# One encoder layer on one core: twenty up blocks split to 16-bit halves within the short sequence's part, stored, and loaded in halves in the up stage; more dots early in it

## The chip, the core and the metric

The kernel runs on one core of one Trainium2 chip. The metric is the device time of one execution in microseconds (us), from the runs shown below; a profile of one further execution is read beside it. A core has five engines, each with its own queue of instructions taken in order: PE (matmuls, and PEld for its weight loads), DVE (vector work), ACT (activations, copies and casts), POOL (masks and DMA issues here) and SP (DMA issues only). They wait for each other through counting semaphores. DMAs are issued from the queues of SP, ACT and POOL and move on 16 shared DMA engines.

## The reference, cut to what matters

One layer of a bidirectional encoder is applied to two groups with shared weights: a prompt of 512 tokens (here sequence A, four tiles of 128) and a sample of 256 tokens (sequence B, two tiles).

```python
h    = rms_norm(x, norm_mix)
proj = h @ w_in                      # q, k, v, the recurrent mixer's q, k, v, o, and gates
att  = rms_norm(diff_attention(aq, ak, av), attn_gain)
mem  = mlstm_mixer(mq, mk, mv, mo, gates)         # forward and backward
x    = x + concat(att, mem) @ w_out
x    = x + peer(rms_norm(x, norm_ffn))            # see below
gate = sigmoid(rms_norm(x, norm_ple) @ ple_w_gate)
x    = x + (p @ ple_w_proj) * gate
return rms_norm(x, norm_final)

def peer(x):                          # 16384 experts of one neuron each
    q = x @ wq                        # 8 heads, 2 halves of 128
    s1, s2 = q_half @ subkeys         # 128 keys per half
    top 16 of each half, top 16 of their sums -> 128 experts per token, softmax g
    a   = x . u[expert]               # a dot product per token and expert
    return sum(gelu(a) * g * v[expert])
```

## The kernel before, in words

All fp32 products that matter are made from two 16-bit halves: a high half (a cast on ACT) and a low half (the difference, a subtraction on DVE), and three bf16 matmul passes (high by high, high by low, low by high).

**Order of the work.** Every engine's queue is written out by hand and goes: norms, then sequence B (project, mixing slots, attention, output projection, queries), then the same for sequence A, then the *up stage*, the *down stage* and a tail (the p and final norms). B's weights are read raw, split on ACT and DVE (`cast_w`, lines 1174 and 1177; `split_w`, lines 1555 and 1559) and stored to DRAM in halves for A.

**Mixing slots of B.** `mixing_slots("B")` has 6 slots. In a slot PE does a projection group (L811) with pieces of the recurrent mixer between (L877 products, L888 weighted sums), ACT does the exponentials (L1231) and copies the projected group out of PSUM (L1252) and the turned one (L1236), POOL masks (L715), DVE rotates (L1627 to L1632), weighs (L1641) and normalises (L1649 to L1661). Odd slots hold a `cast_w` on ACT and a `split_w` on DVE at their end.

**Queries of B.** `queries("B")` has 16 turns, h = 0 to 15. PE projects the query of turn h (24 matmuls, L811) and then scores the query of turn h-1 (L1014). ACT in turn h copies the query (L1342), then `take_scores(h-1)` copies the scores to `sst` (L1325); that buffer has two places, so it waits for the store of turn h-3's scores and for DVE's search in them. POOL stores one of the two tiles' scores (`scores_out`, L721: it waits for `ps_copied` and issues a 64 KB DMA on POOL's own queue). DVE does `top16` (L1782 to L1786). In turns 3 and 7 ACT has a `cast_w` and DVE a `split_w`. When the queries of B are done PE goes on with A's gate rows and projections, for which DVE's `gate_rows` (L1582) copies the gates.

**Experts.** B's 256 tokens gather the rows of their experts by indirect DMA from POOL's queue (L730): a row of `u` is used in a *dot* on DVE (L1864), a row of `v` in a weighted sum, a *row* (L1879). A's 512 tokens instead go through all 16384 experts: in the up stage PE multiplies all tokens by 128 blocks of `u`, in the down stage by 128 blocks of `v`, with the gates of unchosen experts zero.

**Up stage.** For block n of `u` (512 KB): SP loads it raw (`uf`, four places), ACT casts the high half (`cast_u`, L1358), DVE makes the low half (`split_u`, L1754), PE does 24 matmuls (`up`, L1064), ACT applies gelu (L1430) and stores the result. DVE runs two blocks ahead of PE and ACT three. Among the blocks 64 units of one-hot gate matrices are built on DVE (L1951, L1956) and multiplied on PE (L1076) and `turn_tables` (L1084) turns the next tile's tables after DVE's L1848. A planner, `plan_up`, deals DVE's other work (the search for experts of A's tiles, the dots and rows of B) to the blocks: blocks 14 to 121 are four tiles of 27 slots, `TILE_SLOTS`; in the first three a slot gets one dot, and every third slot a second one; in the last tile each gets two; what is left goes to the down stage at an even rate (`DOWN_PLAN`), except 31 rows for the tail.

Of the kernel before, what the change touches and what calls it, by code (L numbers as in the profile page):

```python
# [71 lines left out]
ONCE = {"conv_done": 8, "silu_done": 8, "ps_done": 16, "pq_copied": 16, "nm_done": 8, "mem_squared": 8, "rope_done": 4,  # L72
# [87 lines left out]
TILE_SLOTS = 27  # L160
EARLY_V = 40
# [8 lines left out]
def plan_up(dots):  # L170
# [11 lines left out]
    for t in range(ND):  # L182
# [31 lines left out]
def hymba_layer(nc, x_a, x_b, pT_a, pT_b, norm_mix, w_in, gate_w, gate_b, conv_w, lambda_qk, attn_gain,  # L214
# [3 lines left out]
    with ctx:  # L218
# [102 lines left out]
        assert UB_AT + 4096 <= AV_AT  # L321
        oh = arena[:, HT_AT:HT_AT + 4096].bitcast(BF16).rearrange(
# [145 lines left out]
        u_ready = [sem(f"u_ready{i}") for i in range(4)]  # L468
        uh_done, u_split, up_done, gelu_done = sem("uh_done"), sem("u_split"), sem("up_done"), sem("gelu_done")
# [27 lines left out]
        scr_w = nc.dram_tensor("scr_w", (PER_SEQ, P, DC * 512), F32, kind="Internal").ap()  # L497
        scr_s = nc.dram_tensor("scr_scores", (NT, P, 2 * PH, P), F32, kind="Internal").ap()
# [35 lines left out]
        def _(sp):  # L534
# [42 lines left out]
            for s in ORDER:  # L577
# [15 lines left out]
                if s == "A":  # L593
                    sp.wait_ge(Q[s]["bc_done"], ONCE["bc_done"] + H)
                    for t in range(4):
                        if t == 3:
                            sp.wait_ge(Q[s]["qk_trans"], 2 * nt)
                        load_x(t)
                sp.wait_ge(Q[s]["att_done"], nt * H)
                sp.wait_ge(Q[s]["cat_done"], 2 * nt)  # L600
# [33 lines left out]
            for n in range(NK):  # L634
# [6 lines left out]
                if EARLY_A <= n < EARLY_A + 4:  # L641
# [43 lines left out]
        def _(pool):  # L685
# [47 lines left out]

            pads("B")
            for slot in SLOTS["B"]:
# [41 lines left out]
        def _(pe):  # L777
# [82 lines left out]
            def mixing_slots(s):  # L860
# [32 lines left out]
                def qk_transposes(u):  # L893
                    pe.wait_ge(q["rope_done"], ONCE["rope_done"] * (s == "A") + u + 1)
                    if u >= 1:
                        pe.wait_ge(q["qk_copied"], u)
# [32 lines left out]
            def attend(s):  # L929
# [31 lines left out]
                pe.wait_ge(q["qk_copied"], 2 * nt)  # L961
# [9 lines left out]
            def mix_out(s):  # L971
                q, nt = Q[s], TILES[s]

                def turn_heads(t):
# [3 lines left out]
                    if t >= 2:  # L978
                        pe.wait_ge(q["cat_done"], 2 * (t - 1))
# [5 lines left out]
                def out(i, t):  # L985
                    n, g = w_index(s, NIN + i), nt * i + t
                    if i == 0:
                        pe.wait_ge(q["cat_done"], 2 * (t + 1))
# [69 lines left out]
            def up(n):  # L1058
                pe.wait_ge(u_split, n + 1)
# [72 lines left out]
        def _(act):  # L1132
# [86 lines left out]

            def mixing_slots(s, fill):  # L1220
# [12 lines left out]
                def qk_copy(u):  # L1233
                    act.wait_ge(q["qk_trans"], u + 1)
# [4 lines left out]
                for slot, between in enumerate(SLOTS[s]):  # L1239
# [7 lines left out]
                    if slot < 2 * nt:  # L1247
                        if slot >= 2:
                            act.wait_ge(q["qk_trans"], slot - 1)
# [824 lines left out]
```

## Time and profile before

| | us |
|---|---|
| median of 3 runs (lowest, highest) | 2321.6 (2319.96, 2322.71) |
| the profiled execution's own time | 2323.34 |
| its span, first to last instruction | 2321.6 |
| PE busy in the span | 2134.7 (92%) |
| DVE busy | 1862.1 (80%) |
| ACT busy | 838.8 (36%) |
| POOL busy | 770.3 (33%) |
| mean granted clock of PE | 0.964 |

The profiled execution took 1.7 us more by its own time than its span, and as much more than the median of the runs. Busy shares are averages over the whole span; the stages have different limits. In B's part (from the start to 273 us) and A's (to 727 us) engines take turns; the up stage runs from 727 to 1501 us, the down stage from 1517 to 2183 us, the tail to the end.

### The profile page before, as it was taken

What the parts mean: (1) busy time and instruction counts of PE and PEld (TensorE: products, weight loads), DVE (VectorE), ACT (ScalarE), POOL (GpSimd) and SP (SyncE); (2) the same over time, 40 slices, a digit from 0 to 9 for tenths busy, and PEclk for the clock granted to TensorE, in tenths of its full rate; (3) what the DMA queues carried; (4) which work ended last, traced back from release to release, by engine and by line L of the source; (5) the groups of instructions that cost most, each with busy time, mean ns of one, the idle gap of its engine ahead of it and who ended that gap; (6) DMA issues with size and microseconds to landing.
All of it is one profiled execution on the core that took longest, in us unless ns stands there. A gap on an engine that the chain in (4) does not pass through costs nothing.

```text
span 2321.6 us, 28831 instructions
## 1 busy us (share of the span) xinstructions
PE 2134.7 (92%) x10744; PEld 1074.8 (46%) x10744; DVE 1862.1 (80%) x3479; ACT 838.8 (36%) x1245; POOL 770.3 (33%) x601
## 2 busy tenths in 40 slices
PE   6777998988897999899999999789999999999897
PEld 5345744545453455454454454334444444444443
DVE  6765595688679799999999978688999888888373
ACT  6444213244223344444444444332232333223203
POOL 0000103223232033333433445445445444455150
PEclk9888999998899999999999999989999999999998
DMA  8754525554696478878888899999999999998271
GB/s 304 290 184 136 219 95 186 182 194 143 228 328 205 163 255 317 320 286 321 291 282 313 314 384 356 382 385 366 367 387 389 390 389 387 381 370 327 95 237 62
DMA packets 241260, 650.68 MB, mean 280 GB/s; under 512 B 19040, under 2 KB 93152, under 8 KB 226656
## 3 DMA queue, kind: packets, MB, share of 16 engines
q1 hardware_dynamic: 136976, 302.76, 36.2%
q0 software_dynamic: 74240, 269.52, 31.9%
q10 hardware_dynamic: 29904, 76.56, 8.4%
q8 instruction: 86, 1.41, 0.2%
q14 instruction: 54, 0.44, 0.1%
HBM read 546.00 MB, written 102.76 MB: 279 GB/s over the span
## 4 chain that ended last, share of the span: by engine, by line
DVE 39%; PE 38%; DMA 13%; issue 5%; ACT 3%; POOL 3%; DVEq 0%; ACTq 0%; SPq 0%; POOLq 0%
PE ps L1108 24%; DVE arena L1864 8%; PE ps L811 7%; DMA arena<-peer_u,pk 6%; DMA arena<-peer_v,pk 5%; DVE arena L1754 4%; DVE arena L1956 3%; DVE arena L1951 3%; POOL arena L730 2%; PE ps L793 2%; DVE pk L1786 2%; DVE pk L1783 2%; DVE arena L1596 2%; DVE pk L1785 1%; DVE arena L1784 1%
## 5 line engine op out<-in xcount | busy, mean ns | idle before, releaser
L1064 PE MATMUL ps<-arena 128*128 128x512 bf16 x3072 | 683.9, 383 | 23.5 <-DVE arena L1754 18.1
L1108 PE MATMUL ps<-arena 128*128 128x512 bf16 x3072 | 665.9, 380 | 16.7 <-DVE arena L1983 16.7
L730 POOL DMA_INDIRECT arena<-peer_u,pk x256 | 370.3, 1447 | 746.1 <-DVE pk L1864 563.7
L730 POOL DMA_INDIRECT arena<-peer_v,pk x256 | 368.2, 1438 | 427.3 <-DVE arena L1879 396.6
L1108 PEld LDWEIGHTS ps<-arena 128*128 128x128 bf16 x3072 | 300.9, 98 | 381.7 <-issue 19.9
L1064 PEld LDWEIGHTS ps<-arena 128*128 128x128 bf16 x3072 | 299.7, 98 | 379.4 <-DVE arena L1754 26.2
L811 PE MATMUL ps<-arena 128*128 128x512 bf16 (+1 forms) x2160 | 438.8, 360 | 10.9 <-ACT arena L1197 3.1
L1879 DVE SCALAR_TENSOR_TENSOR arena<-arena,pk 128x1024 f32<-128x1024 f32 x256 | 328.4, 1283 | 78.8 <-DMA arena<-peer_v,pk 69.9
L1864 DVE CUSTOM_DVE_ANT_0 arena<-arena 128x1024 f32<-128x1024 f32 x256 | 306.5, 1218 | 75.7 <-DMA arena<-peer_u,pk 75.0
L811 PEld LDWEIGHTS ps<-arena 128*128 128x128 bf16 x2160 | 214.6, 100 | 211.8 <-issue 32.2
L1468 ACT ACTIVATE arena<-arena 128x1024 bf16<-128x1024 f32 x128 | 134.6, 1054 | 430.0 <-PE ps L1108 237.8
L1430 ACT ACTIVATE arena<-ps 128x512 f32<-128x512 f32 x128 | 76.4, 597 | 328.7 <-PE ps L1064 291.7
L1754 DVE TENSOR_TENSOR arena<-arena 128x1024 bf16<-128x1024 f32 x128 | 156.0, 1220 | 8.2 <-ACT arena L1358 8.1
L1988 DVE TENSOR_TENSOR arena<-arena 128x1024 bf16<-128x1024 f32 x128 | 155.8, 1219 | 0.0
L1358 ACT ACTIVATE arena<-arena 128x1024 bf16<-128x1024 f32 x128 | 135.5, 1060 | 35.7 <-ACT arena L1430 25.1
L1441 ACT ACTIVATE arena<-ps 128x512 f32<-128x512 f32 x128 | 125.9, 1089 | 44.8 <-PE ps L1076 42.0
L793 PE MATMUL ps<-arena 128*128 128x512 f32 (+1 forms) x400 | 127.5, 474 | 1.4 <-ACT arena L1184 1.4
L1983 DVE TENSOR_TENSOR arena<-arena 128x512 bf16<-128x512 f32 x128 | 87.9, 687 | 23.7 <-ACT arena L1473 22.2
L793 PEld LDWEIGHTS ps<-arena 128*128 128x128 f32 x400 | 67.5, 199 | 58.5 <-issue 56.4
L1978 DVE TENSOR_TENSOR arena<-arena 128x512 f32<-128x512 f32 x128 | 87.5, 685 | 0.0
L1076 PE MATMUL ps<-arena 128*128 128x128 bf16 x1024 | 71.6, 222 | 16.5 <-DVE arena L1956 16.5
L1473 ACT ACTIVATE arena<-arena 128x512 bf16<-128x512 f32 x128 | 78.5, 614 | 20.9 <-DVE arena L1978 20.8
(181 smaller groups left out, 1642.9 us busy)
## 6 DMA issues: line engine op xcount, KB each, us to landing
arena<-uT SPq DMA_DIRECT2D x128, 512.0 KB, 5.5
arena<-peer_v SPq DMA_DIRECT2D x64, 1024.0 KB, 15.7
scr_gelu<-arena ACTq DMA_DIRECT2D x128, 256.0 KB, 5.2
scr_gates<-arena ACTq DMA_DIRECT2D x16, 2048.0 KB, 11.8
arena<-scr_gelu SPq DMA_DIRECT2D x64, 512.0 KB, 11.2
arena<-scr_gates SPq DMA_DIRECT2D x32, 1024.0 KB, 16.0
scr_w<-arena SPq DMA_DIRECT2D x13, 2048.0 KB, 11.9
arena<-scr_w SPq DMA_DIRECT2D x13, 2048.0 KB, 10.0
```

What stands on the lines that cost most here:

```text
L730: g.indirect_dma_start(out=u_rows[place], out_offset=None, in_=peer_u if r < NS * NSLOT else peer_v, in_offset=bass.IndirectOffsetOnAxis(a ...
L793: mm = nc.tensor.matmul(out, lhs(c), rhs(c), start=(c == 0), stop=(c == n - 1))
L811: mm = nc.tensor.matmul(out, lhs(a, c), rhs(b, c), start=(c == 0 and a + b == 0), stop=(c == DC - 1 and a == 1))
L1064: mm = nc.tensor.matmul(ps[:, n % 2, :], w[n % 4][:, c, :], x[:, c, :], start=(c == 0 and w is uh and x is xh), stop=(c == DC - 1 and w is ...
L1108: mm = nc.tensor.matmul(ps[:, 2 * t + half, :], abf[b][:, pa, k, t * P:(t + 1) * P], vbf[b][:, pv, k, half * 512:half * 512 + 512], start= ...
L1358: a.activation(uh[n % 4], uf[:, n % 4].rearrange("p (c n) -> p c n", c=DC), ACT.Copy).then_inc(uh_done, 1)
L1441: ins = a.activation(gst[p % 2][:, :, at:at + 4].rearrange("p k t -> p t k"), ps[:, 2 + 2 * (u % 2) + b, :].rearrange("p (t k) -> p t k", ...
L1468: a.activation(vbf[b][:, 0, k], vf[b][:, k], ACT.Copy).then_inc(vh_done, 1)
L1754: v.tensor_tensor(ul[n % 4], x, uh[n % 4], ALU.subtract).then_inc(u_split, 1)
L1864: v.tensor_tensor_reduce(x, x, xn[:, i], 1.0, 0.0, ALU.mult, ALU.add, dots[:, i, k:k + 1]).then_inc(row_used, 1)
L1879: v.scalar_tensor_tensor(x, u_rows[place], coef[:, i, k:k + 1], x, ALU.mult, ALU.add).then_inc(row_used, 1)
L1988: v.tensor_tensor(vbf[b][:, 1, k], vf[b][:, k], vbf[b][:, 0, k], ALU.subtract).then_inc(vl_done, 1)
```

## The change

A list `AHEAD` names 20 blocks of `u`: 9, 14, 19, and so on to 104. They are no longer loaded raw and split in the up stage. Instead, within B's part, ACT's queue loads each raw block (`ahead_load`, into the space of A's x tiles, four places), ACT casts the high half (`ahead_hi`), DVE makes the low half (`ahead_lo`) in one of two places, and POOL stores both halves to a DRAM scratch (`ahead_store`, 512 KB). Six of the blocks go with the six mixing slots of B, fourteen with the turns of B's queries other than 3 and 7. In the up stage ACT's queue loads the halves of block n+4 right after the gelu of block n. The other edits add offsets to shared semaphores, which A's waits now count from, and make the second dot of a slot come every second slot instead of every third in the first three tiles of the up stage.

```diff
+AHEAD = [9 + 5 * k for k in range(20)]
+AHEAD_SLOTS = 3 * TILES["B"]
+AHEAD_QUERIES = [h for h in range(2 * PH) if h not in (3, 7)]
...
-                at[n0 + i] += take(sparse, 1 + (i % 3 == 2))
+                at[n0 + i] += take(sparse, 1 + i % 2)
...
+        AHEAD_AT = (AV_AT + 1024, MO_AT + 1024)
+        ahead_half = [halves(at, D, 2, DC * NK) for at in AHEAD_AT]
...
# SP, up stage
+                if n in AHEAD:
+                    continue
                 if n >= 4:
-                    sp.wait_ge(u_split, n - 3)
+                    sp.wait_ge(u_split, len(AHEAD) + raw_below(n - 3))
...
# POOL, queries of B
                     pool.wait_ge(Q[s]["ps_copied"], q + 1)
                     pool.dma_start(scr_s[5, :, q], sst[s][:, q % 2, 1]).then_inc(score_out[s][q % 2], 16)
+                    if q - 1 in AHEAD_QUERIES:
+                        ahead_store(AHEAD_SLOTS + AHEAD_QUERIES.index(q - 1))
+                ahead_store(len(AHEAD) - 1)
...
+            def ahead_store(k):
+                pool.wait_ge(u_split, k + 1)
+                pool.dma_start(scr_u[k], view(AHEAD_AT[k % 2], D)).then_inc(ahead_out[k % 2], 16)
...
# POOL, mixing slots of B: after the masks of slot i
+                if i:
+                    ahead_store(i - 1)
+            ahead_store(AHEAD_SLOTS - 1)
...
# PE
             def up(n):
-                pe.wait_ge(u_split, n + 1)
+                if n in AHEAD:
+                    pe.wait_ge(ahead_in, 16 * (AHEAD.index(n) + 1))
+                else:
+                    pe.wait_ge(u_split, len(AHEAD) + raw_below(n) + 1)
...
# ACT
+            def ahead_load(k):
+                if k >= 4:
+                    act.wait_ge(u_split, k - 3)
+                act.dma_start(X[:, k % 4], uT[AHEAD[k]]).then_inc(u_ready[k % 4], 16)
+
+            def ahead_hi(k):
+                if k + 3 < len(AHEAD):
+                    ahead_load(k + 3)
+                act.wait_ge(u_ready[k % 4], 16 * (k // 4 + 1))
+                if k >= 2:
+                    act.wait_ge(ahead_out[k % 2], 16 * (k // 2))
+                a.activation(ahead_half[k % 2][:, 0], X[:, k % 4], ACT.Copy).then_inc(uh_done, 1)
...
# ACT, end of each mixing slot of B
+                    if s == "B":
+                        ahead_hi(slot)
...
# ACT, end of each turn of the queries, after take_scores(h - 1) and cast_w
+                    if s == "B" and h in AHEAD_QUERIES:
+                        ahead_hi(AHEAD_SLOTS + AHEAD_QUERIES.index(h))
...
# ACT, after the first norms
+            for k in range(3):
+                ahead_load(k)
...
# ACT, up stage, after gelu(n)
+                if n + 4 in AHEAD:
+                    k = AHEAD.index(n + 4)
+                    if k == 0:
+                        for i in range(2):
+                            act.wait_ge(ahead_out[i], 16 * len(AHEAD) // 2)
+                    act.dma_start(view(UB_AT + (n + 4) % 4 * 1024, 1024), scr_u[k]).then_inc(ahead_in, 16)
...
# DVE, gate_rows
+                if s == "A":
+                    for i in range(2):
+                        dve.wait_ge(ahead_out[i], 16 * len(AHEAD) // 2)
...
+            def ahead_lo(k):
+                dve.wait_ge(uh_done, k + 1)
+                v.tensor_tensor(ahead_half[k % 2][:, 1], X[:, k % 4], ahead_half[k % 2][:, 0], ALU.subtract).then_inc(u_split, 1)
...
# DVE, end of each mixing slot of B
+                    if s == "B":
+                        ahead_lo(slot)
...
# DVE, each turn of the queries, after top16
+                        if h in AHEAD_QUERIES:
+                            ahead_lo(AHEAD_SLOTS + AHEAD_QUERIES.index(h))
```

## Rows read from the trace of the kernel before

**Rows 1.** Windows: us, busy per engine (instructions), clock, DMA share, GB/s.

```profile
116.00:174.00 58.00, 42.52 (x195) 24.13 (x194) 34.75 (x111) 24.21 (x64) 2.25 (x8) 0.80 0.51 184
...
809.00:975.00 166.00, 156.90 (x910) 79.19 (x909) 158.55 (x351) 78.05 (x92) 58.18 (x35) 0.99 0.80 292
...
1139.00:1304.00 165.00, 157.57 (x911) 79.52 (x912) 160.81 (x352) 76.76 (x90) 60.67 (x37) 0.99 0.82 296
1304.00:1469.00 165.00, 160.80 (x932) 80.45 (x931) 133.61 (x172) 75.51 (x88) 83.04 (x54) 1.00 0.97 367
1517.00:2183.00 666.00, 665.33 (x3072) 300.74 (x3070) 560.18 (x589) 192.44 (x247) 316.96 (x213) 1.00 0.99 364
```

**Rows 2.** PE's waits, 809 to 1304 us: total, times, longest.

```profile
PE ps L1076 <- DVE arena L1956: 13.4, 6, 4.8
PE ps L1084 <- DVE pk L1848: 7.5, 3, 3.9
```

**Rows 3.** The page's groups: busy, mean ns | idle before, releaser.

```profile
L1864 DVE CUSTOM_DVE_ANT_0 arena<-arena 128x1024 f32<-128x1024 f32 x256 | 306.5, 1218 | 75.7 <-DMA arena<-peer_u,pk 75.0
...
L1430 ACT ACTIVATE arena<-ps 128x512 f32<-128x512 f32 x128 | 76.4, 597 | 328.7 <-PE ps L1064 291.7
L1754 DVE TENSOR_TENSOR arena<-arena 128x1024 bf16<-128x1024 f32 x128 | 156.0, 1220 | 8.2 <-ACT arena L1358 8.1
...
L1358 ACT ACTIVATE arena<-arena 128x1024 bf16<-128x1024 f32 x128 | 135.5, 1060 | 35.7 <-ACT arena L1430 25.1
```

**Rows 4.** Timeline of ACT, queries of B: start, us, line.

```profile
225.13 0.38 ACT L1342 ACTIVATE arena<-ps 128x256 f32<-128x256 f32 x1 [1.92 <-PE ps L811]
...
236.62 0.38 ACT L1325 ACTIVATE arena<-ps 128x256 f32<-128x256 f32 x1 [2.35 <-DMA scr_scores<-arena]
...
241.68 0.38 ACT L1325 ACTIVATE arena<-ps 128x256 f32<-128x256 f32 x1 [0.25 <-PE ps L1014]
...
265.76 0.38 ACT L1342 ACTIVATE arena<-ps 128x256 f32<-128x256 f32 x1 [2.24 <-PE ps L811]
...
268.83 0.38 ACT L1342 ACTIVATE arena<-ps 128x256 f32<-128x256 f32 x1 [2.24 <-PE ps L811]
```

**Rows 5.** Timeline of POOL in the same turns.

```profile
242.35 0.54 POOL L721 DMA_DIRECT2D scr_scores<-arena  x1 [0.37 <-ACT arena L1325]
```

**Rows 6.** Timeline of DVE in the same turns.

```profile
228.61 0.29 DVE L1782 MAX8 pk<-arena 128x8 f32<-128x128 f32 x1 [2.67 <-ACT arena L1325]
...
230.00 0.28 DVE L1786 FIND_INDEX8 pk<-pk,arena 128x8 uint32<-128x128 f32 x1
```

**Rows 7.** Line 721, POOL's score stores of 64 KB.

```profile
L721 POOL DMA_DIRECT2D scr_scores<-arena x16: 540/540/746, 229.2 to 274.4; - x16
...
DMA to landing us min/median/max: 1.9/4.7/7.3
```

**Rows 8.** DMA issues of the execution: KB each, median us to landing.

```profile
arena<-uT SPq DMA_DIRECT2D x128, 512.0 KB, 5.5
...
y_a<-arena SPq DMA_DIRECT2D x4, 512.0 KB, 2.6
```

**Rows 9.** Line 1329, a DMA issue on ACT's queue.

```profile
L1329 ACTq DMA_DIRECT2D scr_scores<-arena x16: 366/367/379, 629.6 to 715.6; - x16
```

**Rows 10.** Timeline of PE, mixing slots of B.

```profile
112.77 1.22 PE L877 MATMUL ps<-arena 128*128 128x256 f32 x2 [6.59 <-DVE arena L1641]
...
141.39 1.63 PE L888 MATMUL ps<-arena 128*128 128x129 f32 x6 [5.15 <-DVE small L1656]
```

**Rows 11.** Timeline of DVE, the same slots.

```profile
133.68 5.39 DVE L1555 SCALAR_TENSOR_TENSOR arena<-arena,small 128x512 bf16<-128x512 f32 x8 [4.23 <-ACT arena L1174]
```

**Rows 12.** Timeline of PE, after the queries of B.

```profile
272.97 10.54 PE L811 MATMUL ps<-arena,gw 128*36 128x512 bf16 x48
284.35 62.33 PE L811 MATMUL ps<-arena 128*128 128x512 bf16 x288 [0.84 <-DVE arena L1582]
```

**Rows 13.** Timeline of PE, end of the up stage and down stage.

```profile
1516.72 85.33 PE L1108 MATMUL ps<-arena 128*128 128x512 bf16 x384 [16.05 <-DVE arena L1983]
```

More of the change, by code:

```diff
@@ L160, with raw_below, raw_loads @@
 TILE_SLOTS = 27
+AHEAD = [9 + 5 * k for k in range(20)]
+AHEAD_SLOTS = 3 * TILES["B"]
+AHEAD_QUERIES = [h for h in range(2 * PH) if h not in (3, 7)]
+assert AHEAD_SLOTS + len(AHEAD_QUERIES) == len(AHEAD)
+def raw_below(n):
+    return n - sum(1 for m in AHEAD if m < n)
+def raw_loads(n):
+    return sum(1 for m in range(n % 4, n + 1, 4) if m not in AHEAD)
 EARLY_V = 40
@@ L596, in _ @@
                         if t == 3:
-                            sp.wait_ge(Q[s]["qk_trans"], 2 * nt)
+                            sp.wait_ge(Q[s]["qk_trans"], ONCE["qk_trans"] + 2 * nt)
                         load_x(t)
                 sp.wait_ge(Q[s]["att_done"], nt * H)
-                sp.wait_ge(Q[s]["cat_done"], 2 * nt)
+                sp.wait_ge(Q[s]["cat_done"], ONCE["cat_done"] * (s == "A") + 2 * nt)
                 sp.dma_start(wbc, row_of(norm_ffn)).then_inc(wbc_ready, 16)
@@ L732, in gather @@
                                      ).then_inc(row_ready[place], 16)
+            def ahead_store(k):
+                pool.wait_ge(u_split, k + 1)
+                pool.dma_start(scr_u[k], view(AHEAD_AT[k % 2], D)).then_inc(ahead_out[k % 2], 16)
             pads("B")
-            for slot in SLOTS["B"]:
+            for i, slot in enumerate(SLOTS["B"]):
                 for kind, h, j in slot:
@@ L895, in qk_transposes @@
                     if u >= 1:
-                        pe.wait_ge(q["qk_copied"], u)
+                        pe.wait_ge(q["qk_copied"], ONCE["qk_copied"] * (s == "A") + u)
                     for c in range(4):
@@ L960, in attend @@
                 pe.wait_ge(q["proj_copied"], proj_end(s, NIN - 1))
-                pe.wait_ge(q["qk_copied"], 2 * nt)
+                pe.wait_ge(q["qk_copied"], ONCE["qk_copied"] * (s == "A") + 2 * nt)
                 scores_of(0)
@@ L987, in out @@
                     if i == 0:
-                        pe.wait_ge(q["cat_done"], 2 * (t + 1))
+                        pe.wait_ge(q["cat_done"], ONCE["cat_done"] * (s == "A") + 2 * (t + 1))
                     if g >= 4:
@@ L1233, in qk_copy @@
                 def qk_copy(u):
-                    act.wait_ge(q["qk_trans"], u + 1)
+                    act.wait_ge(q["qk_trans"], ONCE["qk_trans"] * (s == "A") + u + 1)
                     t, part = u % nt, u // nt
@@ L1283, in take_att @@
                     h, t = divmod(m, nt)
-                    act.wait_ge(q["att_mm"], m + 1)
+                    act.wait_ge(q["att_mm"], ONCE["att_mm"] * (s == "A") + m + 1)
                     r0 = rz[:, m % 4, 0:1]
@@ L1352, in cast_u @@
             def cast_u(n):
-                act.wait_ge(u_ready[n % 4], 16 * (n // 4 + 1))
+                if n in AHEAD:
+                    return
+                act.wait_ge(u_ready[n % 4], 16 * (raw_loads(n) + len(AHEAD) // 4))
                 if n < 2:
@@ L1393, in _ @@
             forget("B")
+            act.wait_ge(N["hn"], norms_before("mixA", "hn") + 4)
+            for k in range(3):
+                ahead_load(k)
             act.wait_ge(lam_part, 2)
@@ L1751, in split_u @@
             def split_u(n):
-                dve.wait_ge(uh_done, n + 1)
+                if n in AHEAD:
+                    return
+                dve.wait_ge(uh_done, len(AHEAD) + raw_below(n) + 1)
                 x = uf[:, n % 4].rearrange("p (c n) -> p c n", c=DC)
```

10 lines of the change are left out of this document (6 added, 4 removed).

## The prediction

> **What bounds the kernel now.** I read the windows first, then the waits of PE, then the timelines of the places that the change touches. In the down stage PE is busy 665.33 of 666.00 us while DVE has 106 us free: PE sets the pace and DVE's rows lie behind it [rows 1, 13]. In the first three tiles of the up stage it is DVE: 158.55 of 166 us and 160.81 of 165 (the tile between them reads the same), while PE loses 13.4 us waiting for one-hot tables and 7.5 us for gates, all of it DVE work that is late [rows 1, 2]. So a microsecond of DVE work in or out of these tiles is worth nearly a microsecond. In the last tile DVE has 31 us free and waits for gathers instead [rows 1, 3]. In B's queries a turn takes 3.07 us (two copies of ACT's line 1342 start at 265.76 and 268.83, from 225.13 it is 3.12 us each over fourteen turns), and PE sets it: ACT waits 2.24 us of every turn for PE's line 811 [rows 4]. Right after the queries PE runs 10.54 and 62.33 us almost without a gap [rows 12], so whatever B's part loses, all that follows starts later by as much: there is no slack to swallow it.
>
> **What the up stage gets.** DVE loses 20 subtractions of 1.22 us, ACT 20 casts of 1.06 us [rows 3]. The casts are worth nothing there: ACT waits 291.7 us for PE at line 1430 [rows 3]. Of the 20 subtractions, DVE's two-block lead puts 2 before the first tile (PE sets the pace there: nothing), 5, 6 and 5 into the first three tiles and 2 into the last. The new dealing gives each of the first three tiles 4 more dots (13 second dots in 27 slots against 9; one of the steps of the first tile is a "coef" and not a dot, in both). A dot's row has 1.22 us, and on the queue a dot and a subtraction cost the same to within a tenth. So the three DVE-bound tiles get 16 - 12 = 4 operations less: about 4 x 1.22 = 5 us, of which I take 4, because the gathers of 12 more rows must land in time. Bounds: -10 (the 2 subtractions and the shorter waits of the last tile as well) and +4 (dots that wait).
>
> The 12 dots moved forward make room for 12 rows that leave the down stage, 12 operations on DVE; PE covers them with its 665.33 of 666 us, so this is worth nothing [rows 1]. The 16.05 us that PE waits for DVE before the down stage [rows 13] stay: slots 122 to 126 deal three gather-bound steps each before and after. The raw loads of the 20 blocks go, and as many loads of 512 KB come on ACT's queue, issued right after the gelu of the block four earlier, so some three blocks of PE's 5.2 us (666 us by 128) or 16 us before use, against a landing of 5.5 us for the same size [rows 8]: nothing. If one came late PE would wait for it directly.
>
> **What B's queries pay.** The busy sums say that a turn of 3.07 us could hide all of it: ACT has 0.38 + 0.38 + 1.06 us, plus 0.37 of issue [rows 3, 4, 9], DVE one search of 1.67 us (228.61 to 230.28) and one subtraction of 1.22 [rows 3, 6]. But the queues are in order, and the new waits close loops. Follow turn h of ACT. It copies scores h-1 (line 1325), and that raises `ps_copied` to h. Only then does POOL go on to its loop q = h-1: it issues the score store, and behind it `ahead_store` for turn q-1 = h-2. ACT in the same turn h then stands in `ahead_hi`, whose half buffer is that of turn h-2: it waits until exactly this store, of 512 KB, has landed. Queued behind ACT's wait are its cast, the next query copy and the next score copy; PE's line 811 waits for the query copies, its line 1014 for the score copies. So in such a turn everything is in series:
>
> score copy 0.38 + POOL's start 0.29 (the copy at 241.68 ends at 242.06, POOL starts at 242.35) + issue of the score store 0.54 + landing L of the 512 KB store + ACT's start, some 0.1 + cast 1.06 + query copy 0.38 = 2.75 + L [rows 3 to 5].
>
> This holds where h-2, and the queries between, are in the list: h = 2, 6, and 10 to 15, eight turns. In h = 1, 5 and 9 the store is older, but `ahead_hi` first loads block k+3, and that waits for `ahead_lo(k-1)`, which DVE does after its search in the scores that ACT copied a moment ago: 0.38 + 1.67 + 1.22 + issue 0.37 + cast 1.06 + query copy 0.38, with starts some 5.3 us. The turns 0, 4 and 8 have older partners, and 3 and 7 have no new work.
>
> L isn't in the trace: POOL stored 64 KB there, landing in 1.9 us at least, 4.7 in the median, 7.3 at most [rows 7]. A store of 512 KB in the kernel's quiet tail took 2.6 us [rows 8], 0.7 more than the quickest of 64 KB, so I set L between 2.6 and 7.3 + 0.7 = 8.0 and take 4.5: below the median plus 0.7, since six of the eight turns come after B's last raw weights. ACT already waits 2.35 us for such a landing of 64 KB at 236.62 [rows 4].
>
> The sum: 8 x (2.75 + 4.5 - 3.07) = 33.4 and 3 x (5.3 - 3.07) = 6.7, together 40. With L = 2.6 it is 18.2 + 6.7 = 25; with 8.0 it is 61.4 + 6.7 = 68. At the end `gate_rows` of A waits for the last store (search, subtraction, issue and landing, 1.67 + 1.22 + 0.54 + 4.5 = 8 us after the last score copy); PE's gate products of 10.54 us cover that [rows 12], up to L near 7.
>
> The Trainium skill, "DMA: Bandwidth & Descriptors", section "Anatomy of one DMA — SWDGE (gpsimd) path", gives a DMA issued from POOL a fixed 2.0 us plus its bytes at 436 GB/s. That is an estimate of 3.2 us for 512 KB, and of 2.15 for 64 KB, where the rows have 1.9 at least but 4.7 in the median: the rule agrees with the quick ones alone. By it the queries would pay 30 us instead of 40.
>
> **What the mixing slots pay.** Six casts and six subtractions join queues that already set the pace in turn: PE waits 6.59 us for DVE's line 1641 and 5.15 for its line 1656, the latter behind a `split_w` of 5.39 us that `ahead_lo` now lengthens [rows 10, 11]. In the three odd slots I charge the subtraction and a start, 1.35 each; in the even slots 2 and 4, where DVE used to go on while ACT copied and now waits for the cast behind two copies, 2 each. That is 8. Bounds 3 (two odd slots alone) and 6 x (1.06 + 1.22) = 14. The three loads of 512 KB before the slots share the DMA engines with B's raw weights: 1, bounds 0 and 3. PE's granted clock, 0.80 where B's part has gaps [rows 1], will start A's projections low after turns in which PE works a third of the time: 2, bounds 0 and 4.
>
> **Sum.** 40 + 8 + 1 + 2 - 4 = +47 us. On the profiled execution's span of 2321.6 that is 2368.6; its own time of 2323.34 becomes 2370. Since that execution took 1.7 us more than the median of the runs, I predict 2368 for the median.
>
> **Rivals.**
> *The stores land quickly.* L = 2.6 as the quiet store of rows 8: 25 + 11 - 4 = +32, 2354. For it: B's late queries move little else. Against: the median of 4.7 in this very place [rows 7]. By the 3.2 us of the Trainium skill's page named above it would be some 2358. Chance 0.2.
> *The stores land slowly.* L = 8.0, since each turn now also loads 512 KB and B's last 2 MB stores and A's first loads share the engines: 68 + 1 + 11 - 4 = +76, 2398. Chance 0.15.
> *Only ACT and DVE alternate*, the store is never the last to come: the turns whose `ahead_hi` still loads and follows a turn with one (1, 2, 5, 6, 9 to 12) cost 5.3: 8 x 2.23 = 18, with the rest +25, 2347. It needs a landing under 5.3 - 2.75 = 2.55 us. Chance 0.09.
> *The cover holds* (the other side): turns stay at 3.07 as the busy sums allow, the slots' gaps take the rest, and the up stage gains between 4 us and the 21 us that PE waits there now [rows 2]: 2300 to 2318. It decides if ACT's line 1342 still comes every 3.1 us in the turns from 10 on. The order of the waits speaks against it. Chance 0.05.
> *Nothing measurable*: only the slots pay, some 5 us net of the gain. Chance 0.03. A measurement of this kernel can tell about 0.2%, 4.6 us, from no change.
>
> The forecast itself has 0.48. Faster 0.05, same 0.03, slower 0.92. The range, 2338 to 2408, is the lower bounds (25 + 3 - 10 = +18) to just under all upper ones (69 + 14 + 3 + 4 - 0 = +90); what it leaves out is the cover's case, the no-change case and about one in ten of mis-sized sums.
>
> **What the profile after would show.** ACT's query copies some 7 us apart in turns 10 to 15, with ACT waiting for a DMA to the new scratch before the cast, and 5 to 6 us in turns 1, 5 and 9; A's long run of projections starting some 50 us later than 284 us. The tiles of the up stage a microsecond or two shorter each, DVE still above 95% there; the down stage unchanged at 666 us. I am wrong if the turns stay near 3 us, if the stores land in under 2.5 us, or if the first three tiles lose much more than 5 us together.

## The result, and the profile after

The median went from 2320.78 us to 2378.35 us (four runs each, 2318.97 to 2322.71 and 2374.31 to 2380.57): a ratio of 1.0242, 95% interval [1.0227, 1.0258]. Against the 2368 forecast that is 10 us more, inside the range. The profiled execution took 2380.3 us with a span of 2378.6, that is +57.0 on the span where the sum had +47.

In the code after, the lines are shifted: the query copy is L1388 (was L1342), the score copy L1371 (L1325), the score store L739 (L721), PE's projections L839 (L811) and scores L1042 (L1014). New are the cast `ahead_hi` L1262, its raw load L1254, the subtraction `ahead_lo` L1680 and the store `ahead_store` L757.

**Where the time went.** Four stages, each between two instructions that both traces have, in us from the profiles: to the first transposes of B's queries; from there to A's long run of projections (the query stage); A's part, up to the first matmuls of the up stage; the three DVE-bound tiles of the up stage together.

| | to the queries | query stage | A's part | three tiles |
|---|---|---|---|---|
| before | 214.4 | 69.9 | 442.4 | 494.6 |
| after | 220.5 | 122.1 | 444.0 | 494.5 |

The query stage pays 52.2, the slots ahead of it 6.1, A's part 1.6; the blocks ahead of the first tile gave back 2.5 (82.0 to 79.5), the last tile took 0.8 more, the down stage 1.4 less and the tail 0.4 more. Each of these is one execution. In the profiles of the fourteen kernels of this document A's part lay between 436.9 and 445.8 us and the blocks ahead of the first tile between 77.8 and 82.4, so the 1.6 and the 2.5 can't be told from no change; the stretch to the queries lay between 212.6 and 214.9 in the kernels without work in the slots and between 219.7 and 222.4 in those with it, so the slots' price is real, to within some 2 us.

The timeline of PE in the kernel after, two moments of the mixing slots, A's gate products and the start of A's run, answering to [rows 10] and [rows 12]:

```profile
113.28 1.22 PE L905 MATMUL ps<-arena 128*128 128x256 f32 x2 [7.69 <-DVE arena L1707]
...
144.46 1.63 PE L916 MATMUL ps<-arena 128*128 128x129 f32 x6 [6.29 <-DVE small L1722]
...
329.86 12.00 PE L839 MATMUL ps<-arena,gw 128*36 128x512 bf16 x48
342.69 62.33 PE L839 MATMUL ps<-arena 128*128 128x512 bf16 x288 [0.84 <-DVE arena L1644]
```

The two waits in the slots have grown by 1.1 us each, and the run of projections starts 58.3 us later than before. The run of the down stage, answering to [rows 13], starts 58.1 us later, its wait for DVE 2 us longer:

```profile
1574.78 5.54 PE L1139 MATMUL ps<-arena 128*128 128x512 bf16 x16 [18.04 <-DVE arena L2055]
```

ACT's waits in the query stage (total, times, longest):

```profile
ACT arena L1262 <- DMA scr_u<-arena: 55.3, 9, 12.0
ACT arena L1262 <- DVE arena L1680: 15.3, 3, 6.3
...
ACT arena L1388 <- PE ps L839: 3.0, 2, 1.9
```

Before, ACT waited for PE's line 811 [rows 4], in eleven of the sixteen turns and for 22.2 us in all. That is gone but for two turns: ACT stands in `ahead_hi`, nine times at a store (once for 0.5 us only), three times at the subtraction. The timeline of ACT, turns 10 to 14 of the kernel after:

```profile
299.77 1.06 ACT L1262 ACTIVATE arena<-arena 128x1024 bf16<-128x1024 f32 x1 [12.04 <-DMA scr_u<-arena]
300.74 0.36 ACT L1388 ACTIVATE arena<-ps 128x256 f32<-128x256 f32 x1
301.00 0.38 ACT L1371 ACTIVATE arena<-ps 128x256 f32<-128x256 f32 x1
304.23 0.33 ACTq L1254 DMA_DIRECT2D arena<-uT  x1
305.34 1.06 ACT L1262 ACTIVATE arena<-arena 128x1024 bf16<-128x1024 f32 x1 [3.96 <-DMA scr_u<-arena]
306.30 0.36 ACT L1388 ACTIVATE arena<-ps 128x256 f32<-128x256 f32 x1
...
311.70 0.36 ACT L1388 ACTIVATE arena<-ps 128x256 f32<-128x256 f32 x1
...
317.10 0.37 ACT L1388 ACTIVATE arena<-ps 128x256 f32<-128x256 f32 x1
...
327.32 1.06 ACT L1262 ACTIVATE arena<-arena 128x1024 bf16<-128x1024 f32 x1 [9.58 <-DMA scr_u<-arena]
```

And POOL's and SP's lines of the same stretch, from their timelines:

```profile
301.67 0.54 POOL L739 DMA_DIRECT2D scr_scores<-arena  x1 [12.58 <-ACT arena L1371]
302.19 0.54 POOL L757 DMA_DIRECT2D scr_u<-arena  x1
...
288.00 29.46 SPq L566 DMA_DIRECT2D arena<-scr_w  x2
```

Read one turn along these lines: score copy at 301.00, POOL's score store at 301.67, `ahead_store` at 302.19, and only 3.15 us after it ACT's cast at 305.34, then the next query copy at 306.30. Everything is in series, and the quiet ones of turns 10 to 15 take 5.4 to 5.6 us. Two of them took twice that and more: the stores issued at 288.55 and 318.56 went out within 1.5 us of SP's 2 MB loads of A's weights (288.00 and 317.14), and the cast that waited for them began 11.2 and 8.8 us later. The landings of L757, over the execution and in the query stage alone, and the issues of the page that carry the halves (KB each, median us to landing):

```profile
DMA to landing us min/median/max: 2.9/4.4/13.5
...
DMA to landing us min/median/max: 2.9/3.1/11.1
```

```profile
scr_u<-arena POOLq DMA_DIRECT2D x20, 512.0 KB, 4.4
arena<-scr_u ACTq DMA_DIRECT2D x20, 512.0 KB, 7.7
```

The fourteen stores of the query stage fall into two kinds. Nine went out with no transfer of SP's under way and landed in 2.9 to 3.8 us. Five had one of SP's 1 or 2 MB transfers beside them for most of their time and took 6.3 to 11.1; four of these landed 0.9 to 2.8 us after SP's transfer. POOL's own queue is not what delays them: the 64 KB score store that was issued at 288.02, when all that POOL had issued before had landed by 282.7, took 6.8 us beside SP's load of 288.00, and others in quiet turns 1.9. The trace of the kernel before shows the same for a score store of its own, issued at 263.82 beside SP's load of 262.35. The issues at 288.0 of the kernel after, and at 262.4 to 264.2 of the kernel before:

```profile
arena<-scr_w SPq DMA_DIRECT2D x1, 2048.0 KB, 10.3
scr_scores<-arena POOLq DMA_DIRECT2D x1, 64.0 KB, 6.8
```

```profile
arena<-scr_w SPq DMA_DIRECT2D x1, 2048.0 KB, 9.0
scr_scores<-arena POOLq DMA_DIRECT2D x1, 64.0 KB, 6.9
```

The windows of the first two tiles and the down stage, then of the query stage, before and after (columns as in [rows 1]):

```profile
866.00:1032.00 166.00, 158.86 (x915) 79.88 (x914) 158.14 (x354) 72.08 (x86) 58.85 (x39) 0.98 0.83 300
1032.00:1196.00 164.00, 156.22 (x905) 78.76 (x904) 157.31 (x354) 72.33 (x85) 64.23 (x41) 0.99 0.87 320
...
1575.00:2240.00 665.00, 664.90 (x3072) 300.83 (x3070) 548.70 (x578) 192.54 (x247) 298.06 (x201) 1.00 0.98 356
```

```profile
214.40:284.40 70.00, 66.10 (x513) 53.48 (x514) 43.06 (x142) 24.70 (x42) 9.10 (x19) 0.93 0.62 232
...
220.60:342.70 122.10, 80.14 (x513) 60.02 (x513) 59.10 (x156) 36.92 (x56) 16.24 (x33) 0.79 0.65 240
```

The tiles are as long as before and DVE is as full as before; PE's waits there, answering to [rows 2], add up to the same 21 us:

```profile
PE ps L1107 <- DVE arena L2028: 16.0, 8, 4.9
PE ps L1115 <- DVE pk L1920: 5.1, 3, 3.2
```

DVE's groups over the three tiles of the kernel after, and the same two groups of the kernel before:

```profile
L1936 DVE CUSTOM_DVE_ANT_0 arena<-arena 128x1024 f32<-128x1024 f32 x119 | 141.8, 1215 | 7.4 <-DMA arena<-peer_u,pk 6.9
L1824 DVE TENSOR_TENSOR arena<-arena 128x1024 bf16<-128x1024 f32 x65 | 79.4, 1221 | 0.1
```

```profile
L1864 DVE CUSTOM_DVE_ANT_0 arena<-arena 128x1024 f32<-128x1024 f32 x107 | 128.1, 1214 | 1.0 <-DMA arena<-peer_u,pk 0.5
L1754 DVE TENSOR_TENSOR arena<-arena 128x1024 bf16<-128x1024 f32 x81 | 98.9, 1221 | 0.1
```

Sixteen subtractions have gone (19.5 us), twelve dots have come (13.7 us), and dots wait 6.4 us more for their gathered rows: 19.5 - 13.7 - 6.4 is -0.6, next to nothing.

### The profile page after: what moved, and what is told of

The parts are those of the page before. It is cut to its first block, busy times and chain, and to the rows that moved or that the text cites. A ratio compares the mean times of both kernels' runs of the same rounds, so it can differ in the third digit from the quotient of the medians.

```text
span 2378.6 us, 28871 instructions
## 1 busy us (share of the span) xinstructions
PE 2150.0 (90%) x10744; PEld 1081.2 (45%) x10744; DVE 1866.2 (78%) x3479; ACT 838.9 (35%) x1245; POOL 764.1 (32%) x621
## 3 DMA queue, kind: packets, MB, share of 16 engines
q10 hardware_dynamic: 35664, 97.53, 10.6%
## 4 chain that ended last, share of the span: by engine, by line
PE 43%; DVE 36%; DMA 12%; issue 3%; ACT 3%; POOL 2%; ACTq 0%; DVEq 0%; SPq 0%
PE ps L1139 28%; PE ps L839 8%; DVE arena L1936 7%; DMA arena<-peer_u,pk 7%; DVE arena L1824 3%; DMA arena<-peer_v,pk 3%; DVE arena L2028 2%; DVE arena L2023 2%; PE ps L821 2%; DMA scr_u<-arena 2%; DVE pk L1858 2%; DVE pk L1855 2%; DVE arena L1658 2%; PE ps L1095 1%; POOL arena L751 1%
## 5 line engine op out<-in xcount | busy, mean ns | idle before, releaser
L751 POOL DMA_INDIRECT arena<-peer_u,pk x256 | 350.8, 1370 | 721.2 <-DVE pk L1936 537.1
L839 PE MATMUL ps<-arena 128*128 128x512 bf16 (+1 forms) x2160 | 447.0, 365 | 11.4 <-ACT arena L1228 3.1
L839 PEld LDWEIGHTS ps<-arena 128*128 128x128 bf16 x2160 | 219.1, 102 | 217.1 <-issue 32.4
L1527 ACT ACTIVATE arena<-arena 128x1024 bf16<-128x1024 f32 x128 | 134.8, 1055 | 437.0 <-PE ps L1139 349.5
L2060 DVE TENSOR_TENSOR arena<-arena 128x1024 bf16<-128x1024 f32 x128 | 155.8, 1218 | 0.0
L1824 DVE TENSOR_TENSOR arena<-arena 128x1024 bf16<-128x1024 f32 x108 | 131.6, 1220 | 8.5 <-ACT arena L1408 8.3
L1408 ACT ACTIVATE arena<-arena 128x1024 bf16<-128x1024 f32 x108 | 114.2, 1059 | 34.8 <-ACT arena L1483 22.5
```

Source lines behind the costliest of these rows:

```text
L751: g.indirect_dma_start(out=u_rows[place], out_offset=None, in_=peer_u if r < NS * NSLOT else peer_v, in_offset=bass.IndirectOffsetOnAxis(a ...
L839: mm = nc.tensor.matmul(out, lhs(a, c), rhs(b, c), start=(c == 0 and a + b == 0), stop=(c == DC - 1 and a == 1))
L1408: a.activation(uh[n % 4], uf[:, n % 4].rearrange("p (c n) -> p c n", c=DC), ACT.Copy).then_inc(uh_done, 1)
L1527: a.activation(vbf[b][:, 0, k], vf[b][:, k], ACT.Copy).then_inc(vh_done, 1)
L1824: v.tensor_tensor(ul[n % 4], x, uh[n % 4], ALU.subtract).then_inc(u_split, 1)
L2060: v.tensor_tensor(vbf[b][:, 1, k], vf[b][:, k], vbf[b][:, 0, k], ALU.subtract).then_inc(vl_done, 1)
```

## The experiments

The query stage of each below is from its profile; the kernel before has 69.9 us there, the changed one 122.1.

**The store issued first.** POOL issues the 512 KB store of turn q-1 before it waits for the score copy of turn q, no longer behind it.

```diff
                 for q in range(2 * PH):
+                    if q - 1 in AHEAD_QUERIES:
+                        ahead_store(AHEAD_SLOTS + AHEAD_QUERIES.index(q - 1))
                     pool.wait_ge(Q[s]["ps_copied"], q + 1)
                     pool.dma_start(scr_s[5, :, q], ...)
-                    if q - 1 in AHEAD_QUERIES:
-                        ahead_store(AHEAD_SLOTS + AHEAD_QUERIES.index(q - 1))
```

> POOL issues the store of a block's halves before, and not after, its wait for the next score copy; all else as in the changed kernel (2378.35 us). Theory of the series (the wait of ACT for the store of turn h-2 is long because that store is queued behind the score copy of the same turn): the store goes out one turn of ACT earlier, so in turns 10 to 15 a quiet landing of 3 us is covered and ACT waits for DVE's subtraction instead, turns of some 5.3 us; landings of 9 to 12 us behind 2 MB transfers still show in part. About 16 us come back: 2362 (2355 to 2368). Rival of the traffic (the added loads and stores and the added work cost what they cost, in whatever order): 2375 to 2380.

Measured 2365.35 us, ratio 1.0182 [1.0165, 1.0199]; query stage 108.4. Nothing but the place of an issue in POOL's queue has changed, so the 13 us came from the serial loop, as expected. ACT still waits 38.3 us for stores, whose median landing has risen from 4.4 to 6.3 us: a store now goes out 0.3 us behind ACT's raw load of the same turn, and two that had nothing of SP's beside them for most of their time (issued at 276.92 and 305.49) took 5.3 us where such stores took 2.9 to 3.8 in the changed kernel.

**Raw loads two blocks ahead instead of three**, so that `ahead_hi` does not wait for the subtraction of the turn before. (`range(3)` of the first loads becomes `range(2)`.)

```diff
-                if k + 3 < len(AHEAD):
-                    ahead_load(k + 3)
+                if k + 2 < len(AHEAD):
+                    ahead_load(k + 2)
```

> ACT loads the raw blocks two turns ahead instead of three, so that the load no longer waits for DVE's subtraction of the turn before; the stores stay as in the changed kernel (2378.35 us). Theory of the series: the waits of ACT for DVE in turns 1, 5 and 9 (3.3, 6.3 and 5.7 us in the changed kernel, the latter two with a weight split before the subtraction) go, the waits for the stores stay, since they come last in the other turns: some 10 us back, 2368 (2364 to 2374). Rival (the waits for DVE are the larger part, and the stores would land in time if ACT came sooner): 2350 or less.

Measured 2376.62, 1.0216 [1.0197, 1.0235]: within the spread of the changed kernel, and not the 2368 that I expected. ACT's waits of this kernel in the query stage:

```profile
ACT arena L1262 <- DMA scr_u<-arena: 66.7, 11, 12.3
```

The waits for DVE are gone, and the waits for stores took them over (55.3 + 15.3 before, 66.7 now). The loops share their turns, so the price of the shorter one can't be had back alone.

**Both edits.**

> Both edits together: store before the wait for the next score copy, raw loads two turns ahead. Theory of the series: neither loop closes any more within a turn, quiet turns go back to some 3.1 to 3.5 us, and what is left are the landings behind 2 MB transfers, some 10 us in all, and the mixing slots with 6 us: 2338 (2330 to 2348). Rival of the traffic: 2370 or more. The up stage stays as in the changed kernel, its three tiles at 165 us each.

Measured 2369.62, 1.0181 [1.0155, 1.0208]; query stage 112.2. My expectation of 2338 missed by 32 us, the time is that of the rival of the traffic (2370 or more), and the two edits give no more than the first one alone. Whether it is the bytes, as that rival says, the runs with fewer bytes and with three places below decide. From the timeline of ACT in this kernel:

```profile
249.18 1.06 ACT L1262 ACTIVATE arena<-arena 128x1024 bf16<-128x1024 f32 x1 [11.94 <-DMA scr_u<-arena]
257.32 1.06 ACT L1262 ACTIVATE arena<-arena 128x1024 bf16<-128x1024 f32 x1 [0.90 <-DMA scr_u<-arena]
271.82 1.06 ACT L1262 ACTIVATE arena<-arena 128x1024 bf16<-128x1024 f32 x1 [11.73 <-DMA scr_u<-arena]
280.22 1.06 ACT L1262 ACTIVATE arena<-arena 128x1024 bf16<-128x1024 f32 x1 [0.63 <-DMA scr_u<-arena]
```

The waits come in pairs of a long and a short one: with two places the engine still goes round once per landing, two turns at a time, and the landings are now 7.7 us in the median of the execution. The loop had been opened at its instructions and was still closed at its buffers.

**Both edits, and the old number of dots.**

```diff
-                at[n0 + i] += take(sparse, 1 + i % 2)
+                at[n0 + i] += take(sparse, 1 + (i % 3 == 2))
```

> Both edits, and the dots dealt as in the kernel before (a second dot every third slot). Theory that DVE sets the pace of the first three tiles and that the 12 added dots with their late gathers ate the gain: 16 subtractions of 1.22 us less and nothing added, the three tiles shrink from 165 to 158 to 159 us each, 17 us less than with both edits alone: some 2321 (2312 to 2330). Rival (PE or the gathers limit the tiles, so DVE work taken out is worth nothing): within 4 us of the run with both edits.

Measured 2357.68, 1.014 [1.0123, 1.0157], 12 us below the kernel with both edits. The step of 17 that I expected came out in part, the time of 2321 not at all: it was built on the 2338 of the run above. Its three tiles took 160.7, 159.9 and 158.6, 15.0 us less than with the dots (166.1, 164.7 and 163.5); the other stages moved by up to 5.5 us. This is the base of the three that follow; its query stage is 115.3.

**Small stores**: in the queries 32 KB in place of 512 KB. The up stage then reads other halves.

```diff
+                n = D if k < AHEAD_SLOTS else 64
-                pool.dma_start(scr_u[k], view(AHEAD_AT[k % 2], D)).then_inc(...)
+                pool.dma_start(scr_u[k][:, 0:n], view(AHEAD_AT[k % 2], n)).then_inc(...)
```

> The kernel with both edits and no more dots (2357.68 us), but the fourteen stores from B's queries carry 32 KB instead of 512 KB (the rest is left out; the up stage then loads halves that were stored in the mixing slots). In that kernel B's queries with A's gate rows take 115 us against 70 in the kernel before, although neither loop closes within a turn. Theory of the landing (two places for halves, and stores that land only after 9 to 13 us among the other transfers): small stores land in 2 to 7 us as POOL's score stores do, the stage falls to some 78 to 85 us, the time to some 2324 (2318 to 2332). Rival (the queue order and the work on ACT and DVE): 2345 or more.

**Small loads**: in the queries the raw blocks are read at 32 KB, so that the halves are made of other data.

```diff
+                n = D if k < AHEAD_SLOTS else 64
-                act.dma_start(X[:, k % 4], uT[AHEAD[k]]).then_inc(...)
+                act.dma_start(X[:, k % 4, 0:n], uT[AHEAD[k]][:, 0:n]).then_inc(...)
```

> The same base (2357.68 us), but the fourteen raw loads of B's queries carry 32 KB instead of 512 KB (the rest is left out, the casts read what lies there); the stores are whole. If the sheer bytes on the DMA engines make the stores land late, half of the added bytes gone brings back about half of the 45 us: 2335 (2328 to 2342). If it is the stores' own 512 KB behind the 2 MB transfers of the weights, with two places: 2345 to 2355.

**Three places for the halves**, all bytes as in the base. (With it `k % 2` becomes `k % 3` where a half is used, with a semaphore more, and POOL waits for the stores before A's pads.)

```diff
-        AHEAD_AT = (AV_AT + 1024, MO_AT + 1024)
+        AHEAD_AT = (AV_AT + 1024, MO_AT + 1024, VM_AT + 1032)
```

> The same base (2357.68 us) with three places for the halves instead of two, so that a store has a whole turn more to land. If the late landings are a matter of time (9 to 13 us in some turns, 3 in the others), some 15 to 20 us come back: 2340 (2334 to 2347). If the bytes alone set the pace of the queries, nothing does: 2352 or more.

Small stores gave 2337.75 (1.0073 [1.0051, 1.0094], query stage 94.0), small loads 2345.28 (1.0097 [1.0074, 1.0119], 99.2), three places 2336.4 (1.0069 [1.0045, 1.0093], 92.9). The third place came out as the theory of time had it (2340), against 2352 or more if bytes alone set the pace; the small stores missed their 2324 by 14 us and their 78 to 85 for the stage by 9; the small loads lie at the near end of the second of their two cases. A third place with every byte kept is worth as much as taking fifteen sixteenths of the stores' bytes away: the wait is for a place, and what makes the place late is a long landing. But a store of 32 KB was not always quick. The landings of the fourteen small stores, and ACT's timeline with them:

```profile
DMA to landing us min/median/max: 1.7/4.1/8.1
```

```profile
265.27 1.06 ACT L1263 ACTIVATE arena<-arena 128x1024 bf16<-128x1024 f32 x1 [8.82 <-DMA scr_u<-arena]
...
284.04 1.06 ACT L1263 ACTIVATE arena<-arena 128x1024 bf16<-128x1024 f32 x1 [7.17 <-DMA scr_u<-arena]
```

Not all of such a wait is landing: the stores in question were issued at 258.94 and 278.67, 2.5 and 1.8 us after ACT began to wait, because POOL itself had to wait for the subtraction, and landed after 6.3 and 5.3 us. Beside no transfer of SP's a 32 KB store landed in 1.7 to 2.6 us. So a store's own bytes are not what makes its landing long; what moves beside it is. The small loads say the same from the other side: 16.1 us less in the stage with the stores left whole.

**Six blocks in the slots alone**, none in the queries, old dots (`AHEAD` = 14, 19, to 39).

> Only the six blocks of the mixing slots are split early (blocks 14 to 39 by fives), nothing in the queries, and the dots dealt as in the kernel before. The slots cost some 6 us as in the changed kernel, where the queries' first transposes start 6.1 us later; six subtractions leave the first tile of the up stage, 5 to 6 us: 2321 (2317 to 2326), no difference from the kernel before that can be told. Rival (the early split is paid even without the queries, or is free in the slots): 2327 or more, or 2316 or less.

Measured 2319.03, 0.9996 [0.9983, 1.0009]. The stretch to the queries grew by 5.3 us (214.4 to 219.7), and the first tile, in which all six blocks lie, shrank by 5.7 (165.9 to 160.2); the other two stayed (164.1 and 164.3). Price and gain cancel, as expected.

**The dots alone**, in the kernel before.

> The kernel before with nothing of the change but the number of dots early in the up stage (one or two by turns instead of one, one, two). Nothing is taken out of the vector engine's up stage here. Theory that this engine and the gathers set the pace of the tiles: taking the old dots in the version with twenty blocks took 15 us off its three tiles, so the new ones cost here about the same, some 12 more dots of 1.19 us, 14 us, in the first tiles, given back in part by the dots that the later ones no longer have (the down stage showed no gain): 2330 to 2340, 2335 taken. Rival, that the dots only move: 2321, no difference.

Measured 2333.83, 1.0046 [1.0031, 1.0061]; three tiles of 170.1, 169.2 and 168.7, 13.4 us more. The windows of the three tiles, DVE alone for the kernel before, all engines for this one:

```profile
808.00:1303.00 495.00, 478.33 (x1051) 0.99 0.81 294
```

```profile
803.70:1311.80 508.10, 475.65 (x2723) 237.17 (x2721) 492.61 (x1077) 229.86 (x269) 192.62 (x119) 0.98 0.83 299
```

DVE has 14.3 us more to do and the tiles are 13 us longer. The down stage, whose rows these dots thin out, takes 665.3, 1.2 less than before: PE covers it, as it did before.

**Six blocks in the queries alone**, spread out, with both edits and the old dots.

```diff
-AHEAD = [9 + 5 * k for k in range(20)]
-AHEAD_QUERIES = [h for h in range(2 * PH) if h not in (3, 7)]
+AHEAD = [18, 30, 45, 57, 72, 84]
+AHEAD_SLOTS = 0
+AHEAD_QUERIES = [0, 2, 5, 8, 11, 13]
```

> Six blocks only (18, 30, 45, 57, 72, 84), split in query slots 0, 2, 5, 8, 11 and 13 of the short sequence, none in its layers; halves stored before the wait for the next score, raw loads two ahead, the old number of dots. A block then has two or three turns of about 5 us, 10 to 15 us, before its place is needed again. Theory that it is the wait for the store that costs: with that wait gone a turn of the scalar engine grows by at most its cast, 2.75 us, and where that engine was idle by less: the queries' stage grows by 0 to 12 us, say 6, instead of 45 in the version with twenty blocks and the old dots; the up stage gives back about 0.75 us a block (15.1 us for twenty in its tiles), 4 to 5 us: 2322, within 2317 to 2328. Rival, that the casts themselves cost in full whatever the wait: six times 3.2 us (45 us over 14 blocks) is 19 us, less 5: 2335.

**The same six in a row**: `AHEAD_QUERIES = [8, 9, 10, 11, 12, 13]`.

> The kernel of g_spread_six with one difference: the same six blocks take the query slots 8 to 13, one right after another, instead of 0, 2, 5, 8, 11 and 13. Loads, casts, subtractions, stores and their bytes are the same. Theory that the wait for a half place that is still being stored is what costs: the first two turns pay nothing, the four after them stand at the store of two turns before, at about 4 to 5 us each (54 us over 11 such waits in the version with twenty blocks, no more dots and both edits): the queries' stage some 10 to 20 us longer than in g_spread_six, 2328 to 2338, 2333 taken. Rival, that it goes by the number of blocks alone: as g_spread_six, 2318.

Spread out: 2318.12, 0.998 [0.9967, 0.9994], query stage 74.4. In a row: 2326.26, 1.0024 [1.0007, 1.0041], query stage 81.2. ACT's wait for stores in the one in a row, which the spread one has not at all:

```profile
ACT arena L1258 <- DMA scr_u<-arena: 17.3, 4, 7.9
```

Same bytes, same casts, same subtractions, and one is faster than the kernel before and the other slower, each by 0.2%. Four waits, in the last four of the six turns, as expected; the stage lost 6.8 us where I expected 10 to 20. ACT's waits at the score copy fell at the same time, from 28.1 us in the spread version to 17.1, and 17.3 less these 11.0 is 6.3. By the ratios the one in a row is 10 us slower; of the two profiled executions one is the slowest of its twelve runs (2325.55) and the other the fastest of its seven (2322.80), so the stages' 6.8 is the weaker figure. The spread version is the quickest kernel here. (Its text calls 2.75 us the cast: the cast is 1.06, and 2.75 is the whole series without the landing.)

**Eight blocks, every second turn, three places**: `AHEAD` = 18, 27, to 81, `AHEAD_QUERIES` = 0, 2, to 14.

> Eight blocks (18, 27, 36, and so on to 81) in every second query slot of the short sequence (0, 2, 4 to 14), none in its layers, with three places for the halves, the early store, raw loads two ahead and the old number of dots. A place is needed again only six turns, some 20 us, after its cast. Theory: no wait for a store; the stage grows by 0.7 us a block (4.5 us for the six of g_spread_six), 5 to 6 us, and the tiles give back 1.1 a block (6.8 us for six), 9: 2318 against a kernel before of 2321.6, within 2313 to 2322. Rival, that with eight the scalar engine or the score stores, whose landings it already waits for, become late: 10 us or more in the stage, 2323 or above.

Measured 2322.75, 1.0004 [0.9994, 1.0014]: by the stage, the rival. There is no wait for a place, and the three tiles gave back 9.3 us (485.4), but the query stage grew by 11.2 (81.1). ACT's wait for the landing of a score store was 4.9 us over three turns in the kernel before; in the version with six spread out, and in this one:

```profile
ACT arena L1365 <- DMA scr_scores<-arena: 18.1, 4, 6.6
...
ACT arena L1368 <- DMA scr_scores<-arena: 24.7, 5, 6.6
```

The 64 KB score stores of POOL's queue land after 6.4 us in the median; it was 4.7 [rows 7]. Some stand behind a 512 KB store: those issued at 266.75, 273.75 and 281.38 landed at 273.00, 280.64 and 289.15, 0.2 to 0.5 us after the store in front of them.

## Why the prediction was right, and where its sum was off

**The bound** was read rightly. PE follows DVE in the three tiles: 14.3 us more of DVE made them 13.4 longer, 17.9 us less (460.45 busy against 478.33, with both edits and the old dots) 15.4 shorter. Nothing after the queries took up their delay.

**The series loop** is there turn by turn. Turns 2, 6 and 10 to 15 wait for a store, 1, 5 and 9 for the subtraction, the eleven that the prediction listed. The formula 2.75 + L gives 5.65 for a quiet turn with L = 2.9, and 5.4 to 5.6 were measured. That moving one issue in POOL's queue gave 13 us back, and that six blocks in a row wait where six spread out do not, shows the loop by experiment.

**L was mis-sized**; this is the largest term that was off. From the issue of the store to ACT's cast, less 0.1, the eight were 9.1, 6.8, 11.1, 3.0, 2.9, 2.9, 8.7 and 2.9 us: 5.9 in the mean and not 4.5. With it 8 x (2.75 + 5.9 - 3.07) is 45. "Six of the eight turns come after B's last raw weights" was true and not enough: two of the six stores went out beside SP's 2 MB loads for A. They are not there because the stage grew longer: the kernel before has two such loads in its queries already, issued at 262.35 and 271.89, beside score stores that landed after 6.9 and 6.3 us; the sum left them out, and only the rival of the slow stores named them. The Trainium skill, "DMA: Bandwidth & Descriptors", section "Anatomy of one DMA — SWDGE (gpsimd) path", would have 3.2 us here, as an estimate. The nine stores with nothing of SP's beside them agree with it (2.9 to 3.8), the five beside SP's transfers do not (6.3 to 11.1).

**The three turns of the subtraction** were mis-sized too. From query copy to query copy in both traces, the eight turns cost 43.5 us (forecast 33.4) and the three 11.0 (forecast 6.7), for turns 5 and 9 took 8.0 and 7.3 us instead of 5.3: before their searches DVE had the weight split of the turn two before, one of the two here from its timeline, which the forecast's chain of 5.3 lacks.

```profile
254.02 4.49 DVE L1618 TENSOR_TENSOR arena<-arena 128x2048 bf16<-128x2048 f32 x2
```

The other five turns gave back 0.7, and the stretch from the last score copy to A's run of projections took 9.0 instead of 10.6: 43.5 + 11.0 - 0.7 - 1.6 is the 52.2.

**The slots** cost 6.1 together with the early loads, against 8 + 1, and 5.3 with the slots alone. **PE's clock** at A's start: 2 was set. A's 48 gate products took 12.00 us at a mean granted clock of 0.88, before 10.54 [rows 12] at 1.00, so 1.5 went there, inside the query stage; the run of projections behind them took 62.33 in both. That the total came out 10 us above the forecast and no more is in part luck, the sum of errors that partly cancel: the queries cost 12 more, the up stage gave 2 to 3 less, the slots cost 3 less.

**The up stage** gave nothing in the three tiles, where I had set 4: the four operations saved were 5.8 us, and dots waited 6.4 us more for their gathered rows. The bound "+4 (dots that wait)" named this. Ahead of the first tile, where I had set nothing, the one trace has 2.5 less, which is within the spread. That the dots took back what the twenty blocks gave is shown both ways: 15.0 us when they are taken out of the version with both edits, 13.4 when they alone are put into the kernel before.

**The rivals.** "The cover holds" fell with the query copies at 5.4 us and more. "Stores land quickly" is nearly true of half of the eight turns (2.9 to 3.0) and "slowly" of the other half (6.8 to 11.1); the mean lay between my value and the slow one's. "Only ACT and DVE alternate" needed landings under 2.55 us, and none of these stores had one.

**What stays open.** With three places and the twenty blocks the query stage is still 23 us too long, and ACT's waits for stores (20.3), at the score copy (11.4), for raw loads (2.9) and for the subtraction (1.9) share that. That late landings come with SP's transfers is read from which stores had one beside them; no run moved or left out SP's loads, so what they cost by themselves was not measured. ACT's 512 KB raw loads have a part too: close behind one of them two stores took 5.3 us (the version with the store first), while with the small loads the five stores with nothing of SP's beside them took 2.9 each.

## What to carry to other kernels

Before work is put into the gap of a stage, follow its buffers once round: which landing must come before the place is used again, and whose queue issues that transfer behind which wait. The busy sums fit here (2 to 3 us of work in turns of 3.07) and the stage became 75% longer; with the same work two or three turns apart it cost 0.7 us a block for six blocks, and every second turn 1.4 for eight. And count what the freed engine is given in exchange: twelve new dots took back sixteen subtractions.

## What was not expected of the hardware

How long a store took to land had little to do with its size here. In the changed kernel's query stage 512 KB landed in 2.9 to 3.8 us when SP moved nothing, and in 6.3 to 11.1 beside a 1 or 2 MB transfer of SP's; 64 KB took 1.9 us in quiet turns and 6.8 and 7.4 beside SP's loads; the 32 KB stores took 1.7 to 8.1. The DMA engines were busy 65% of the stage. And the stage that stalls ran at a lower clock: the same 513 matmuls kept PE busy 66.10 us at a mean granted clock of 0.93 before, and 80.14 us at 0.79 after. These are means over stretches at the two levels (2.4 and 1.2 GHz); PE was busy 94% of the stage before and 66% after, and in the run of projections behind it the clock was at the upper level again, 1.00.
